# Output projection as seven block products, with the weights' low parts moved from GpSimd to VectorE

## The chip, the cores and the metric

The kernel runs on one core of a Trainium2 chip. The metric is the device time of one execution in microseconds, the median of three runs.

## What is computed

One decoder block: RMSNorm of x (512 tokens, 1024 channels), one input projection, a sparse-attention branch and a state-space branch, each gated and projected to 1024 channels, a merge of the two, one output projection, a residual and a final RMSNorm. The change lies in the last lines:

```python
branch_a = (o_nsa * jax.nn.silu(gate_nsa)) @ w_proj_nsa[l]
...
branch_b = (o_s5 * jax.nn.silu(gate_s5)) @ w_proj_s5[l]
mg_a, mg_b = jnp.split(mg, N_BRANCHES, axis=-1)
merged = jax.nn.sigmoid(mg_a) * branch_a + jax.nn.sigmoid(mg_b) * branch_b
x = x + merged @ w_out[l]
...
return rmsnorm(x, final_g)
```

## The kernel before

Every large product is made of three fp32r matmuls (mm3): each operand is split into a high part (rounded to fp32r) and a low part (what is left), and low x high, high x low and high x high are added in PSUM. Weights come in blocks of 128 x 1024 numbers. SP loads a block into one of three raw buffers (NRAW), ScalarE writes its high part into one of two slots (NSPLIT; split_hi, L794), GpSimd subtracts it from the whole, in four pieces of 256, to make the low part (L743). ScalarE may start on a block when TensorE is done with the block two places ahead (wait_used), SP when the low part of the block three places ahead is made.

The merge stage runs over four quarters dp, each of six blocks of 24 matmuls of 512 columns: pb (state-space branch, tiles B), two mgb (its gate, MB), pa (attention branch, A), two mga (MA). ScalarE takes the tanh of a gate (L1054); VectorE multiplies (L1915, L1920), adds the two branches (tile d of merged, channels on the partitions, 512 tokens wide) and splits the sum into m_hi (L1925) and m_lo (L1926).

The output projection takes merged as the stationary side and w_out as the moving side: WA0 to WA3 (512 of the 1024 output channels, one bank for each 128 tokens), then W2 and W3 (256 channels each, four and four groups of 256 columns). VectorE adds each result to x in r_sb (residual, L1936) and multiplies by the final gain (L1943), ScalarE sums squares (L1064), and after W3 the last part is done for each 128 tokens: root on ScalarE (L1081), inverse root on VectorE (L1511 to L1530), scaling (L1967, L1968 on VectorE, L1085 on ScalarE) and two output transfers of 256 KB. The order on each engine is written out by hand; engines wait on semaphores.

## Time and profile before

| | us |
|---|---|
| runs | 429.33, 428.94, 428.74; median 428.94 |
| profiled execution, its own time | 428.72 |
| its span, first to last instruction | 426.9 |
| busy: TensorE, VectorE, ScalarE, GpSimd | 410.9, 262.6, 203.9, 202.9 |
| merge stage, second to last quarter | 275.5 to 374.4 |
| output projection on TensorE | 374.4 to 420.8 |

Times in the rows count from the span's start. A matmul's row shows more than the distance to the next one, as matmuls overlap. PEld is TensorE's weight load, SPq a transfer issued by SP.

### The profile page before, as it was taken

The numbers are of one execution on the slowest core, as the hardware profiler recorded it, in microseconds if no ns is written. First come the engines' busy times: TensorE is split into PE (matmuls) and PEld (weight loads), VectorE is DVE, ScalarE is ACT, GpSimd is POOL, SyncE is SP. The second block draws the span as 40 slices with busy tenths as digits, with TensorE's granted clock in tenths as the row PEclk, the third lists the DMA queues.
The fourth block names the chain that finished last, engine by engine and source line by source line (L and its number), as shares of the span: only waits on it lengthen the run. The fifth ranks groups of instructions, "written<-read, shape, count | busy, mean of one in ns | idle before, by whom it ended". The sixth has DMA issues, their size and how long they took to land.

```text
span 426.9 us, 7481 instructions
## 1 busy us (share of the span) xinstructions
PE 410.9 (96%) x2768; PEld 338.6 (79%) x2768; DVE 262.6 (62%) x632; ACT 203.9 (48%) x401; POOL 202.9 (48%) x262
## 2 busy tenths in 40 slices
PE   5899999999999998999999999999999999999994
PEld 4688878888778886777787878788788788878994
DVE  2779999899989998998989601420321331331455
ACT  6744487823434668987766422222212222231533
POOL 0364452464269712236242565555665665565630
PEclk9999999999999999999999999999999999999998
DMA  8995992733932345101010137452243333233105
GB/s 288 156 255 160 156 268 60 215 78 99 267 82 47 99 85 166 51 1 51 2 51 27 24 94 271 139 132 78 77 111 89 97 99 100 98 99 100 49 6 192
DMA packets 72291, 48.23 MB, mean 113 GB/s; under 512 B 20912, under 2 KB 67648, under 8 KB 72256
## 3 DMA queue, kind: packets, MB, share of 16 engines
q1 hardware_dynamic: 71952, 47.43, 42.7%
q8 instruction: 22, 0.36, 0.4%
q10 hardware_dynamic: 304, 0.33, 0.2%
q14 instruction: 13, 0.11, 0.1%
HBM read 43.23 MB, written 4.19 MB: 111 GB/s over the span
## 4 chain that ended last, share of the span: by engine, by line
PE 55%; DVE 30%; SPq 4%; ACT 4%; issue 3%; POOL 1%; DMA 1%; DVEq 0%; POOLq 0%; ACTq 0%
PE bank L1095 16%; PE bank L1097 15%; PE bank L1096 15%; DVE bank L1508 6%; DVE X L1508 5%; PE bank L1378 3%; PE bank L1399 3%; PE bank L1360 2%; DVE prob L1855 2%; SPq L573 1%; DVE s5p L1508 1%; ACT prob L1005 1%; DVE pwt L1508 1%; DMA d_on_diagonal<-in_s_d 1%; DVE prob L1878 1%
## 5 line engine op out<-in xcount | busy, mean ns | idle before, releaser
L743 POOL TENSOR_TENSOR w_lo<-raw,w_hi 128x256 fp32r<-128x256 f32 (+2 forms) x220 | 165.3, 783 | 140.5 <-ACT w_hi L794 129.8
L1095 PE MATMUL bank<-hT_lo,w_hi 128*128 128x512 f32 x288 | 114.8, 399 | 1.3 <-DVE hT_lo L1548 1.1
L1097 PE MATMUL bank<-hT_hi,w_hi 128*128 128x512 f32 x288 | 112.3, 390 | 0.0
L1096 PE MATMUL bank<-hT_hi,w_lo 128*128 128x512 f32 x288 | 112.2, 390 | 0.0
L794 ACT ACTIVATE w_hi<-raw 128x1024 fp32r<-128x1024 f32 (+2 forms) x56 | 58.4, 1043 | 65.6 <-PE bank L1097 65.0
L1095 PEld LDWEIGHTS bank<-hT_lo,w_hi 128*128 128x128 f32 x288 | 54.1, 188 | 15.0 <-issue 3.0
L1097 PEld LDWEIGHTS bank<-hT_hi,w_hi 128*128 128x128 f32 x288 | 54.1, 188 | 11.6
L1096 PEld LDWEIGHTS bank<-hT_hi,w_lo 128*128 128x128 f32 x288 | 54.1, 188 | 10.3
L1005 ACT ACTIVATE prob<-prob,nmax 128x128 f32<-128x128 f32 (+2 forms) x64 | 35.1, 551 | 9.4 <-DVE nmax L1855 9.4
L1054 ACT ACTIVATE tmp<-bank 128x512 f32<-128x512 f32 x16 | 9.6, 597 | 60.0 <-PE bank L1097 57.5
L1920 DVE SCALAR_TENSOR_TENSOR tmp<-tmp,bank 128x512 f32<-128x512 f32 x8 | 5.5, 688 | 49.6 <-ACT tmp L1054 49.6
L1915 DVE SCALAR_TENSOR_TENSOR tmp<-tmp,bank 128x512 f32<-128x512 f32 x8 | 5.5, 688 | 47.3 <-ACT tmp L1054 37.5
L1855 DVE CUSTOM_DVE_ANT_0 prob<-bank,causal 128x128 f32<-128x128 f32 (+2 forms) x64 | 27.2, 486 | 3.7 <-PE bank L1360 3.6
L1878 DVE TENSOR_SCALAR prob<-prob,coef,gate 128x128 f32<-128x128 f32 (+2 forms) x64 | 28.1, 491 | 0.9
L1095 PE MATMUL bank<-w_lo,m_hi 128*128 128x256 f32 (+1 forms) x80 | 26.3, 329 | 0.9 <-POOL f_lo L743 0.6
L1096 PE MATMUL bank<-w_hi,m_lo 128*128 128x256 f32 (+1 forms) x80 | 26.1, 326 | 0.0
L1097 PE MATMUL bank<-w_hi,m_hi 128*128 128x256 f32 (+1 forms) x80 | 26.0, 325 | 0.0
L1378 PE MATMUL bank<-ident,prob 128*128 128x128 f32 x160 | 22.2, 277 | 1.2 <-DVE probT L1864 1.2
L1508 DVE TENSOR_TENSOR bank<-X,bank 128x512 f32<-128x512 f32 (+4 forms) x42 | 22.2, 528 | 1.5
L1378 PEld LDWEIGHTS bank<-ident,prob 128*128 128x128 f32 x160 | 17.8, 140 | 5.5 <-issue 2.2
L1399 PEld LDWEIGHTS bank<-probT,v_tok 128*64 128x64 f32 x288 | 16.4, 137 | 5.6 <-issue 4.1
L1508 DVE TENSOR_TENSOR X<-X,bank 128x256 f32<-128x256 f32 (+7 forms) x47 | 19.6, 416 | 1.6
(254 smaller groups left out, 744.4 us busy)
## 6 DMA issues: line engine op xcount, KB each, us to landing
raw<-in_w_in SPq DMA_DIRECT2D x28, 512.0 KB, 4.0
raw<-in_w_in SPq DMA_DIRECT2D x16, 256.0 KB, 3.9
raw<-in_w_out SPq DMA_DIRECT2D x8, 512.0 KB, 3.6
...
```

Source lines behind the costliest of these rows:

```text
L743: ins = nc.gpsimd.tensor_tensor(lo[:, ks, cs], whole[:, ks, cs], hi[:, ks, cs].bitcast(F32), ALU.subtract)
L794: nc.scalar.activation(split_views(name)[0], view(raw, k % NRAW, dims), ACT.Copy)\
L1005: nc.scalar.activation(pi, pi, ACT.Exp, scale=-1.0, bias=nmax[:, s % 4, g, k:k + 1], accum_out=den[:, s % 4, g, k:k + 1]).then_inc(e_done, 1)
L1054: drain(nc.scalar.activation(tmp[:, 0, :], bk(f"{kind}{d}")[:, :], ACT.Tanh, scale=0.5), f"{kind}{d}")
L1095: nc.tensor.matmul(dst, w[0], x[1], start=first, stop=False, skip_group_check=True)
L1096: nc.tensor.matmul(dst, w[1], x[0], start=False, stop=False, skip_group_check=True)
L1097: return nc.tensor.matmul(dst, w[0], x[0], start=False, stop=last, skip_group_check=True)
L1378: ins = nc.tensor.transpose(bk(job)[:, col:col + P], prob[:, w % 4, g, c + P * kt:c + P * kt + P], ident[:, :])
L1399: ins = nc.tensor.matmul(o[DH * g:DH * g + DH, P * at[0][0]:P * at[0][0] + n], v_tok[:, kt, b, DH * g:DH * g + DH], probT[:, 2 * (w % 2) + ...
L1508: link(V.tensor_tensor(o, x, y, op))
L1855: drain(V.tensor_tensor_reduce(prob[:, s % 4, g, c:c + n], bk(job)[:, c:c + n], causal[:, T - n:T], 1.0, 3.0e38, ADD, ALU.min, nmax[:, s % ...
L1878: V.tensor_scalar(pi, pi, coef[:, s % 4, g, k:k + 1], gate[:, i, HPG * g + r, 1 + b:2 + b], MUL, MUL)\
```

## The change

The output projection is cut into 2 x 2 blocks: merged into token halves and channel halves of 512, w_out into four blocks of 512 x 512 (b11, b12, b21, b22). Seven block products P1 to P7 (Winograd's form of Strassen's scheme) take the place of eight. Each is 256 tokens by 512 by 512: two token tiles t, four steps of channels, mm3: 24 matmuls of 512 columns. P3's second tile is cut into two of 256 columns. P1, P2 and P3 take plain blocks of w_out from the raw buffers, P5, P7, P6, P4 differences of blocks, which VectorE makes in place (right_combination, 128 x 1024 each, eight of them, from the second quarter on); SP loads the four blocks whole for that (1 MB each, w_out_block). On the left side stand merged tiles, and combinations of them: left_difference (instead of the right half of tiles 0 to 3), left_sums (four, in the last quarter and behind it) and s4. P6 accumulates in P1's banks, P4 in P7's, P3_0 in P5_0's, each after VectorE has added what stood there.

The low parts of all blocks from pb1 on are made by VectorE, one subtraction of 128 x 1024 each (low_after); so are those of the 14 pieces of w_out (low_part; each product has two pieces of 256 channels; their high parts by ScalarE in high_part). GpSimd's list ends before pb1. Merged tiles are kept whole until their combinations are made. Output tiles finish in the order 2, 3, 1, 0; what follows the last matmul is the addition of P3_1b, two inverse roots and two scalings on VectorE.

```diff
-    b += [(f"wa{n}", 1) for n in range(4)]
-    b += [(f"wo{q}_{h}", 1) for q in (2, 3) for h in range(2)]
+    b += [(f"wo{n}_{h}", 0) for n in ("11", "21", "22") for h in range(2)]
...
+PRODUCTS = ("P1", "P7", "P2", "P6", "P4", "P5", "P3")
+PIECE_PLACE = ("oT", "w0", "w1", "h0", "h1", "h2", "h3", "oT", "w0", "w1", "h0", "h1", "h2", "h3")
+PIECE_BEHIND = ("A7", "MA6", "MA7", "MA7", "MA7", "MA7", "MA7", "P1_1", "P1_1", "P7_1", "P7_1", "P2_1", "P2_1", "P6_1")
+FIRST_LOW_ON_VECTOR = "pb1"
...
+    for n, reads_of in (("P1", (1, 1)), ("P7", (1, 1)), ("P2", (1, 1)), ("P5", (1, 2))):
+        for t in range(2):
+            pj(f"{n}_{t}", reads_of[t])
+    for n, base, reads_n in (("P6", "P1", 3), ("P4", "P7", 1)):
+        for t in range(2):
+            use(f"{n}_{t}", jobs[f"{base}_{t}"][0], reads_n)
+    use("P3_0", jobs["P5_0"][0])
+    for n, base in (("P3_1a", "P2_0"), ("P3_1b", "P2_1")):
+        use(n, jobs[base][0])
...
+                if name in ("mgb2", "mgb3", "mga3", "mgb4"):
+                    if name == "mgb2":
+                        sp.wait_ge(f_split, 4)
+                    w_out_block((0, 2, 3, 1)[("mgb2", "mgb3", "mga3", "mgb4").index(name)])
+            for i in (2, 3, 1, 0):
+                if i != 1:
...
-            for j, name in enumerate(split_names):
+            for j, name in enumerate(split_names[:split_at[FIRST_LOW_ON_VECTOR]]):
...
+            def high_part(p):
+                product = PRODUCTS[p // 2]
+                if product in PLAIN:
+                    name = f"wo{PLAIN[product]}_{p % 2}"
+                    ac.wait_ge(raw_full[block_at[name] % NRAW], raw_count[name])
+                else:
+                    ac.wait_ge(t_made, 2 * COMBINED.index(product) + p % 2 + 1)
+                wait_fill(ac, PIECE_BEHIND[p])
+                nc.scalar.activation(piece_parts(p)[0], piece_whole(p), ACT.Copy).then_inc(piece_high, 1)
...
+            for p in range(7, 13):
+                high_part(p)
+            for k in range(4):
+                ac.wait_ge(s4_made, k + 1)
+                nc.scalar.activation(s4_hi[:, k, :], merged_whole[4 + k][:, 0:256], ACT.Copy).then_inc(s4_high, 1)
...
+            def piece_products(product, half, t, dst, cols, first, last):
+                p = 2 * PRODUCTS.index(product) + half
+                wait_piece_low(pe, p)
+                w = piece_parts(p)
+                for kk in range(2):
+                    ins = mm3(dst, left_side(product, 2 * half + kk, t), [v[:, kk, cols] for v in w],
+                              first and kk == 0, last and kk == 1)
+                return ins
+            every = slice(0, 512)
+            for product in ("P1", "P7"):
+                pe.wait_ge(m_split, 4)
+                for half in range(2):
+                    for t in range(2):
+                        job = f"{product}_{t}"
+                        if half == 0:
+                            open_bank(pe, job)
+                        ins = piece_products(product, half, t, bk(job)[:, :], every, half == 0, half == 1)
+                        if half == 1:
+                            fill(ins, job)
...
+            for product in ("P2", "P6", "P4", "P5"):
...
+                for t in range(2):
+                    job = f"{product}_{t}"
+                    open_bank(pe, job)
+                    for half in range(2):
+                        ins = piece_products(product, half, t, bk(job)[:, :], every, half == 0 and product in ("P2", "P5"), half == 1)
+                    fill(ins, job)
+            pe.wait_ge(s4_split, 4)
+            open_bank(pe, "P3_0")
+            for half in range(2):
+                ins = piece_products("P3", half, 0, bk("P3_0")[:, :], every, False, half == 1)
+            fill(ins, "P3_0")
+            for job, cols in (("P3_1a", slice(0, 256)), ("P3_1b", slice(256, 512))):
+                open_bank(pe, job)
+                for half in range(2):
+                    ins = piece_products("P3", half, 1, bk(job)[:, 0:256], cols, half == 0, half == 1)
+                fill(ins, job)
...
+                k, above, here = d - 4, merged_whole[d - 4], merged_whole[d]
+                s1, s2 = s_whole[:, 0, :], s_whole[:, 1, :]
+                tt(s1, above[:, 256:512], here[:, 256:512], ADD)
+                tt(s2, s1, above[:, 0:256], SUB)
+                split_sum(s_whole[:, :, :].rearrange("p a b -> p (a b)"), f_hi[:, k, :], f_lo[:, k, :]).then_inc(s_split, 1)
+                V.tensor_tensor(here[:, 0:256], here[:, 0:256], s2, SUB).then_inc(s4_made, 1)
+                ve.wait_ge(s_split, k + 1)
+                ve.wait_ge(s4_made, k + 1)
...
+                n = 2 * COMBINED.index(product)
+                left, right, blocks_read = dict(P5=(b12, b11, (0, 2)), P7=(b22, b12, (3,)), P6=(b22, b11, ()), P4=(b21, b22, (1,)))[product]
...
+                V.tensor_tensor(piece_whole(2 * PRODUCTS.index(product) + h), left[:, ks, :], right[:, ks, :], SUB).then_inc(t_made, 1)
...
+            def low_part(p):
+                (hi, lo), whole = piece_parts(p), piece_whole(p)
+                ve.wait_ge(piece_high, p + 1)
+                V.tensor_tensor(lo, whole, hi.bitcast(F32), SUB).then_inc(piece_low, 1)
...
+            def low_after(name):
+                j = split_at[name] + NSPLIT
+                if split_at[FIRST_LOW_ON_VECTOR] <= j < len(split_names):
+                    block_j = split_names[j]
+                    (hi, lo), whole = split_views(block_j), view(raw, block_at[block_j] % NRAW, wdims(block_j))
+                    ve.wait_ge(hi_done, j + 1)
+                    V.tensor_tensor(lo, whole, hi.bitcast(F32), SUB).then_inc(low_on_vector, 1)
...
             for dp in range(4):
+                if dp > 0:
+                    low_after(f"pb{dp}")
+                if dp == 3:
+                    wait_fill(ve, "B7")
+                    left_sums(4)
...
                                                  in1=bk(f"B{d}")[:, :], op0=ADD, op1=MUL), f"B{d}")
+                    if dp > 0:
+                        low_after(f"mgb{d}")
+                    if dp == 2:
+                        right_combination("P7", d % 2)
+                    if dp == 3:
+                        right_combination("P4", d % 2)
+                    if d == 6:
+                        left_sums(5)
+                low_after(f"pa{dp}")
+                if dp == 3:
+                    low_part(0)
...
-                    tt(tmp[:, 3, :], tmp[:, 3, :], tmp[:, 1 + d % 2, :], ADD)
-                    link(V.tensor_copy(m_hi[:, d, :], tmp[:, 3, :]))
-                    V.tensor_tensor(m_lo[:, d, :], tmp[:, 3, :], m_hi[:, d, :].bitcast(F32), SUB).then_inc(m_split, 1)
+                    low_after(f"mga{d}")
+                    whole = merged_whole[d]
+                    tt(whole, tmp[:, 3, :], tmp[:, 1 + d % 2, :], ADD)
+                    if d == 6:
+                        low_part(1)
+                    n = 256 if d < 4 else T
+                    ins = split_sum(whole[:, 0:n], m_hi[:, d, 0:n], m_lo[:, d, 0:n])
+                    if d < 4:
+                        ins = left_difference(d)
+                    ins.then_inc(m_split, 1)
...
+                    if dp == 1:
+                        right_combination("P5", d % 2)
+                    if dp == 2:
+                        right_combination("P6", d % 2)
+                    if d == 6:
+                        left_sums(6)
+            low_part(2)
+            low_part(3)
...
+            def add_product(job, i, cols, behind=()):
                 wait_fill(ve, job)
-                n, width = tiles.stop - tiles.start, cols.stop - cols.start
-                r2 = r_sb[:, tiles, cols]
-                V.scalar_tensor_tensor(out=r2, in0=bk(job)[:, 0:n * width].rearrange("p (i c) -> p i c", i=n), scalar=0.125,
-                                       in1=r2, op0=MUL, op1=ADD).then_inc(r_done, 1)
+                for other, n in behind:
+                    wait_read(ve, other, n)
+                r = r_sb[:, i, cols]
+                drain(V.scalar_tensor_tensor(out=r, in0=bk(job)[:, 0:cols.stop - cols.start], scalar=0.125, in1=r,
+                                             op0=MUL, op1=ADD), job)
...
+            left_sums(7)
+            low_part(4)
+            low_part(5)
+            ve.wait_ge(x_again, 16)
+            ve.wait_ge(gfin_in, 16)
+            for t in range(2):
+                add_product(f"P1_{t}", t, low)
...
+            for t in range(2):
+                add_product(f"P2_{t}", t, low, [(f"P1_{t}", 1)])
+            low_part(10)
+            low_part(11)
+            for k in range(4):
+                ve.wait_ge(s4_high, k + 1)
+                V.tensor_tensor(s4_lo[:, k, :], merged_whole[4 + k][:, 0:256], s4_hi[:, k, :].bitcast(F32), SUB).then_inc(s4_split, 1)
+            ve.wait_ge(fin_sq, 2)
+            times_gain(slice(0, 2), low)
+            for t in range(2):
...
+            low_part(12)
+            for t in range(2):
+                add_product(f"P4_{t}", 2 + t, low, [(f"P6_{t}", 1)])
+            low_part(13)
+            ve.wait_ge(fin_sq, 4)
+            mean_so_far(slice(0, NT), ssq4[:, :, 0])
+            add_product("P5_0", 2, high, [("P6_0", 2)])
...
+            add_product("P3_0", 0, high, [("P6_0", 3)])
+            scaled_by_gain(2, high, rms[:, 3, 2:3], y_high_ready[2])
+            add_product("P3_1a", 1, slice(512, 768), [("P5_1", 2)])
+            scaled_by_gain(3, high, rms[:, 3, 3:4], y_high_ready[3])
+            add_product("P3_1b", 1, slice(768, 1024), [("P5_1", 2)])
+            ve.wait_ge(fin_sq, 8)
+            V.scalar_tensor_tensor(out=fin_part[:, 0, 1:2], in0=ssq4[:, 1, 1:2], scalar=1.0 / D, in1=fin_part[:, 0, 1:2],
+                                   op0=MUL, op1=ADD).then_inc(part_done, 1)
+            ve.wait_ge(part_done, 3)
+            ts(fin_part[:, 1, 1:2], fin_part[:, 0, 1:2], -0.5, None, MUL)
+            inv_0 = inverse(1, 0, 1, 7)
+            inv = inverse(2, 1, 2, 9)
+            scaled_by_gain(1, high, inv, y_high_ready[1])
+            scaled_by_gain(0, high, inv_0, y_high_ready[0])
```

On VectorE, the end of tile 2's two branches in the second quarter. Before (rows from there to tile 3's end):

```order
L1920 SCALAR_TENSOR_TENSOR tmp<-tmp,bank5 128x512 [waits bank5_filled,bank7_drained]
L1508 TENSOR_TENSOR tmp<-tmp 128x512 [waits bank1_drained,bank5_drained]
L1925 CAST m_hi<-tmp 128x512 [waits dve_chain]
L1926 TENSOR_TENSOR m_lo<-tmp,m_hi 128x512 [waits dve_chain]
L1920 SCALAR_TENSOR_TENSOR tmp<-tmp,bank6 128x512 [waits bank6_filled,bank0_drained,merged_split]
```

Now (w_lo is a weight block's low part, m_2 the whole merged tile 2, s_whole a combination, b11 and b12 blocks of w_out):

```order
L2116 SCALAR_TENSOR_TENSOR tmp<-tmp,bank5 128x512 [waits bank5_filled,bank7_drained]
L2089 TENSOR_TENSOR w_lo<-raw,w_hi 128x1024 [waits w_hi_done,bank1_drained,bank5_drained]
L1640 TENSOR_TENSOR m_2<-tmp 128x512
L2045 CAST m_hi<-m_2 128x256 [waits dve_chain]
L2046 TENSOR_TENSOR m_lo<-m_2,m_hi 128x256 [waits dve_chain]
L1640 TENSOR_TENSOR s_whole<-m_2 128x256
L2045 CAST m_hi<-s_whole 128x256 [waits dve_chain]
L2046 TENSOR_TENSOR m_lo<-s_whole,m_hi 128x256 [waits dve_chain]
L2074 TENSOR_TENSOR b11<-b12,b11 128x1024 [waits w_out_12_in,w_out_11_in,merged_split]
```

A low part of 1024 stands ahead of the addition, the splitting is done in two halves with a difference between them, and a block difference follows.

On VectorE, the output projection from the last merged tile to the first additions. Before:

```order
L1920 SCALAR_TENSOR_TENSOR tmp<-tmp,bank6 128x512 [waits bank6_filled,bank0_drained,merged_split]
L1508 TENSOR_TENSOR tmp<-tmp 128x512 [waits bank2_drained,bank6_drained]
L1925 CAST m_hi<-tmp 128x512 [waits dve_chain]
L1926 TENSOR_TENSOR m_lo<-tmp,m_hi 128x512 [waits dve_chain]
L1936 SCALAR_TENSOR_TENSOR r_sb<-bank1,r_sb 128x512 [waits gfin_in,bank1_filled,x_again,merged_split]
L1936 SCALAR_TENSOR_TENSOR r_sb<-bank2,r_sb 128x512 [waits bank2_filled]
L1936 SCALAR_TENSOR_TENSOR r_sb<-bank3,r_sb 128x512 [waits bank3_filled]
L1936 SCALAR_TENSOR_TENSOR r_sb<-bank4,r_sb 128x512 [waits bank4_filled]
L1943 TENSOR_TENSOR r_sb<-r_sb,gfin 128x2x512 [waits final_squares] x2
```

Now (hT, oT, w: places that hold the 14 pieces; f_hi, f_lo: left combinations):

```order
L2046 TENSOR_TENSOR m_lo<-tmp,m_hi 128x512 [waits dve_chain]
L2080 TENSOR_TENSOR w_lo<-b12,w_hi 128x1024 [waits piece_high_done,merged_split]
L2080 TENSOR_TENSOR hT_lo<-b12,hT_hi 128x1024 [waits piece_high_done]
L1640 TENSOR_TENSOR s_whole<-m_3,tmp 128x256
L1640 TENSOR_TENSOR s_whole<-s_whole,m_3 128x256 [waits dve_chain]
L2045 CAST f_hi<-s_whole 128x512 [waits dve_chain]
L2046 TENSOR_TENSOR f_lo<-s_whole,f_hi 128x512 [waits dve_chain]
L2061 TENSOR_TENSOR tmp<-tmp,s_whole 128x256
L2080 TENSOR_TENSOR hT_lo<-raw,hT_hi 128x1024 [waits piece_high_done,s4_made,merged_combination_split]
L2080 TENSOR_TENSOR hT_lo<-raw,hT_hi 128x1024 [waits piece_high_done]
L2148 SCALAR_TENSOR_TENSOR r_sb<-bank1,r_sb 128x512 [waits bank1_filled,gfin_in,x_again]
L2148 SCALAR_TENSOR_TENSOR r_sb<-bank2,r_sb 128x512 [waits bank2_filled]
```

Where the additions followed the last split at once, two low parts, a left_sums and two more low parts stand between.

On VectorE, after the last matmul. Now (bank6 is P3_1b's):

```order
L2226 SCALAR_TENSOR_TENSOR fin_part<-ssq4,fin_part 128x1 [waits final_squares]
L1643 TENSOR_SCALAR fin_part<-fin_part 128x1 [waits final_part_done]
L1643 TENSOR_SCALAR rms<-ssq4,fin_part 128x1 [waits final_squares,dve_chain]
L1656 RECIPROCAL rms<-rms 128x1 [waits final_sqrt,dve_chain]
L1646 SCALAR_TENSOR_TENSOR rms<-rms 128x1 [waits dve_chain]
L1662 SCALAR_TENSOR_TENSOR rms<-rms 128x1 [waits dve_chain]
L1643 TENSOR_SCALAR rms<-ssq4,fin_part 128x1 [waits final_squares,final_root]
L1656 RECIPROCAL rms<-rms 128x1 [waits final_sqrt,dve_chain]
L1646 SCALAR_TENSOR_TENSOR rms<-rms 128x1 [waits dve_chain]
L1662 SCALAR_TENSOR_TENSOR rms<-rms 128x1 [waits dve_chain]
L2175 SCALAR_TENSOR_TENSOR r_sb<-r_sb,rms,gfin 128x512 [waits final_root]
L2175 SCALAR_TENSOR_TENSOR r_sb<-r_sb,rms,gfin 128x512
```

Before, the last 128 tokens had one such chain and two scalings of 256; now two chains stand one behind the other, and two scalings of 512.

## Rows read from the trace of the kernel before

**Rows 1.** The page's part 1: busy us (share of the span) and instructions.
```profile
PE 410.9 (96%) x2768; PEld 338.6 (79%) x2768; DVE 262.6 (62%) x632; ACT 203.9 (48%) x401; POOL 202.9 (48%) x262
```

**Rows 2.** Table by stage: us, busy us (count) by engine, granted clock, DMA share, GB/s.
```profile
300.00:320.00 20.00, 19.93 (x88) 16.11 (x88) 6.67 (x8) 4.50 (x6) 11.91 (x15) 1.00 0.33 83
376.00:396.00 20.00, 20.00 (x90) 16.45 (x89) 4.56 (x6) 4.66 (x5) 12.26 (x16) 1.00 0.31 104
```

**Rows 3.** Timeline of TensorE in the output projection: start, us, engine, line, operation.
```profile
374.41 0.50 PE L1095 MATMUL bank<-w_lo,m_hi 128*128 128x512 f32 x1
...
374.99 0.39 PE L1097 MATMUL bank<-w_hi,m_hi 128*128 128x512 f32 x1
...
396.35 0.28 PE L1095 MATMUL bank<-w_lo,m_hi 128*128 128x256 f32 x1
...
401.98 0.28 PE L1097 MATMUL bank<-w_hi,m_hi 128*128 128x256 f32 x1
...
420.68 0.28 PE L1097 MATMUL bank<-f_hi,m_hi 128*128 128x256 f32 x1
```

**Rows 4.** Timeline of ScalarE, then VectorE, about two merge blocks and the stage's end.
```profile
281.27 1.06 ACT L794 ACTIVATE w_hi<-raw 128x1024 fp32r<-128x1024 f32 x1 [4.29 <-PE bank L1097]
...
374.43 0.60 ACT L1054 ACTIVATE tmp<-bank 128x512 f32<-128x512 f32 x1 [3.90 <-PE bank L1097]
374.92 1.05 ACT L794 ACTIVATE w_hi<-raw 128x1024 fp32r<-128x1024 f32 x1
...
369.62 0.69 DVE L1920 SCALAR_TENSOR_TENSOR tmp<-tmp,bank 128x512 f32<-128x512 f32 x1 [10.19 <-ACT tmp L1054]
...
375.12 0.69 DVE L1920 SCALAR_TENSOR_TENSOR tmp<-tmp,bank 128x512 f32<-128x512 f32 x1 [2.06 <-ACT tmp L1054]
375.84 0.69 DVE L1508 TENSOR_TENSOR tmp<-tmp 128x512 f32<-128x512 f32 x1
```

**Rows 5.** Groups by line and shape on VectorE: count, busy us, mean ns, idle.
```profile
L1926 DVE TENSOR_TENSOR m_lo<-tmp,m_hi 128x512 fp32r<-128x512 f32 x8 | 8.8, 1106 | 0.3
...
L1925 DVE CAST m_hi<-tmp 128x512 fp32r<-128x512 f32 x8 | 6.8, 847 | 0.3
...
L1908 DVE CAST z_hi<-z 128x512 fp32r<-128x512 f32 x4 | 1.5, 419 | 0.0
...
L1543 DVE TENSOR_TENSOR w_lo<-raw,w_hi 128x512 fp32r<-128x512 f32 x1 | 0.7, 686 | 0.0
```

**Rows 6.** Timeline of GpSimd: low parts, first without VectorE beside them, then with.
```profile
265.75 2.82 POOL L743 TENSOR_TENSOR w_lo<-raw,w_hi 128x256 fp32r<-128x256 f32 x4 [2.62 <-ACT w_hi L794]
271.61 3.75 POOL L743 TENSOR_TENSOR w_lo<-raw,w_hi 128x256 fp32r<-128x256 f32 x4 [3.04 <-ACT w_hi L794]
```

**Rows 7.** Timeline of VectorE: neighbours in the attention and in the output projection.
```profile
204.28 0.69 DVE L1864 COPY probT<-bank 128x512 f32<-128x512 f32 x1
204.88 0.68 DVE L1841 TENSOR_TENSOR tmp<-bank,tmp 128x512 f32<-128x512 f32 x1
...
410.31 1.23 DVE L1943 TENSOR_TENSOR r_sb<-r_sb,gfin 128x1024 f32<-128x1024 f32 x1 [0.98 <-ACT z L1064]
411.46 0.16 DVE L1508 TENSOR_TENSOR fin_part<-ssq 128x4 f32<-128x4 f32 x1
```

**Rows 8.** Timeline of VectorE after TensorE's last matmul.
```profile
420.99 0.42 DVE L1936 SCALAR_TENSOR_TENSOR r_sb<-bank,r_sb 128x256 f32<-128x256 f32 x1
422.00 0.21 DVE L1511 TENSOR_SCALAR rms<-ssq,fin_part 128x1 f32<-128x1 f32 x1 [0.58 <-ACT qr L1064]
...
423.04 0.35 DVE L1967 TENSOR_SCALAR r_sb<-r_sb,rms 128x256 f32<-128x256 f32 x1
423.30 0.48 DVE L1968 SCALAR_TENSOR_TENSOR r_sb<-r_sb,rms,gfin 128x256 f32<-128x256 f32 x1
```

**Rows 9.** Table by stage, two stretches of the second quarter's loads.
```profile
262.50:265.00 2.50, 2.50 (x12) 2.07 (x12) 0.00 (x0) 0.39 (x1) 0.63 (x1) 1.00 0.94 341
272.50:275.00 2.50, 2.50 (x12) 2.06 (x11) 1.53 (x2) 0.00 (x0) 2.50 (x4) 1.00 0.01 3
```

More of the change, by code:

```diff
@@ new lines, in _ @@
+            left_sums(7)
[5 more added lines that the diff above has]
+                add_product(f"P1_{t}", t, low)
+            low_part(6)
+            low_part(7)
+            for t in range(2):
+                add_product(f"P7_{t}", 2 + t, high)
+            low_part(8)
+            low_part(9)
+            for t in range(2):
+                add_product(f"P2_{t}", t, low, [(f"P1_{t}", 1)])
@@ new lines, in _ @@
+            low_part(10)
[5 more added lines that the diff above has]
+            times_gain(slice(0, 2), low)
+            for t in range(2):
+                add_product(f"P6_{t}", 2 + t, low)
+                add_product(f"P6_{t}", 2 + t, high, [(f"P7_{t}", 1)])
+                add_product(f"P6_{t}", t, high)
```

316 lines of the change are left out of this document (176 added, 140 removed).

## Prediction

> **What bounds the kernel now.** I read the page's busy shares first. TensorE is busy for 96% of the span and no other engine for more than 62% [rows 1], so a change counts where it shortens TensorE's own work, makes TensorE wait, or lengthens what follows its last matmul. The table by stage shows both stages that the change touches full of matmuls: in the merge stage 88 in 20 us, with VectorE busy for 6.67 us and GpSimd for 11.91 us; in the output projection 90 in 20 us, VectorE at 4.56 [rows 2]. The granted clock is 1.00 in both. In the timeline a matmul's "busy" 0.39 us overlaps its neighbours; what counts is the distance between starts: from 374.99 to 396.35 us 94 steps, 0.2272 us for 512 columns; from 396.35 to 401.98 us 47 steps, 0.1198 us for 256 [rows 3]. The projection begins at 374.41 us, and its last matmul's slot ends at 420.68 + 0.12 = 420.80 us: 46.39 us.
>
> **The change, part by part.**
>
> *Matmuls.* Before: 96 wide (21.81 us) and 192 narrow (23.00 us), together 44.81; the other 1.58 us are late starts. After: seven products of 24 wide ones, of which 12 are cut into 24 narrow: 156 x 0.2272 + 24 x 0.1198 = 38.32 us. The first two steps, from 374.41 to 374.99 us, are 0.13 us slower than that; kept, 38.45 us. **TensorE: -7.94 us**, if it finds all its operands.
>
> *Low parts on VectorE in the merge stage.* A block is 24 wide matmuls, 5.45 us. Its high part on ScalarE starts when the block two places ahead of it is done, so it must be split within the 5.45 us of the block between. Counted from that block's first start (374.41), the tanh starts 0.02 us later and the high part 0.51, and it takes 1.05 [rows 3, 4]. The subtraction: of two SBUF operands, 1024 wide, the trace has 1.23 us [rows 7]; 512 wide 0.69 [rows 5]. With one operation of VectorE ahead of it that is 0.51 + 1.05 + 0.69 + 1.23, with the handing over some 3.7 us of 5.45: 1.7 to spare. In the last quarter VectorE has per block at most 0.69, a low part 1.15, a combination of w_out 1.15 and a left_sums 2.45 (prices below): 5.44 us, all its time, but it does the low part first and the others behind it. What was 11.91 us of GpSimd's time in 20 [rows 2] costs the path nothing either way; if VectorE's queue runs over, some tenths of a microsecond. I take 0. ScalarE's six more high parts and four small ones stand in a stage where it is busy for 4.66 us in 20 [rows 2]: 0 too.
>
> What the subtraction costs beside GpSimd is another thing: a 512-wide cast is 0.847 us there and 0.419 alone, a subtraction 1.106 and 0.686 [rows 5], and GpSimd's own series is 3.75 us beside VectorE and 2.82 alone [rows 6]. From the second quarter on GpSimd has nothing left to do, so I use the undisturbed values. The Trainium skill (Perfetto Trace Analysis, Optimizing Scalar/DVE Operations) speaks against the move: GpSimd and VectorE share a read port of SBUF, so shifting operations between the two might not help. By that rule the low parts keep the disturbed price, which is the slower case among the rivals (434.8 us); by the rows it is the sum below.
>
> *VectorE in the output projection.* Here the cover may run out. Independent operations of VectorE start 0.08 us before the one ahead has ended (410.31 + 1.23 against 411.46; 204.28 + 0.69 against 204.88) [rows 7], one that reads its result 0.03 to 0.04 us after it (375.12 + 0.69 against 375.84) [rows 4]. So 1024 wide takes 1.15 us in a row, 512 wide 0.61, 256 wide 0.34. Before, merged tile 6 starts at 369.62 us and tile 7 at 375.12, when its tanh is there [rows 4]. After, tile 6 costs 0.73 + 0.73 + a low part 1.15 + 0.46 + 0.73 (a cast is 0.42) and left_sums (0.46 + 0.46 + 0.46 + 0.61 + 0.46 = 2.45), 6.25 us: tile 7 starts at 375.87. From there to the addition of P5_0, which frees bank 7 for P3_0, stand: tile 7 itself 2.65; 12 low parts 13.80; left_sums 2.45; 14 additions 8.54; four 256-wide low parts 1.36; a multiplication by the gain 1.15; two small ones 0.41; the last addition 0.69: 31.05 us, to 406.92. TensorE comes to P3_0 at 374.41 + 0.13 + 144 x 0.2272 = 407.25. The margin is 0.33 us in 31; one per cent of VectorE's durations is as much. The same sum for the first half of P7 gives 375.87 + 2.65 + 1.23 = 379.75 against 380.0. Bounds: 0 (durations as read) and 1.2 us (5% more). **I take +0.40**, nearer the lower end, since the durations repeat to some ns in the rows.
>
> *The end.* Before, VectorE's last addition starts 0.19 us after TensorE's end and its last operation ends at 423.30 + 0.48 = 423.78: 2.98 us [rows 8]. After: 0.19, addition 0.34, two small ones 0.41, two inverse roots one behind the other (one is 423.04 - 422.00 = 1.04, of which 0.18 are a wait for ScalarE's root; without it 0.86 and some handing over, 0.91) 1.82, two 512-wide scalings (the one of 256 with three operands is 0.48, so 0.75; 0.67 and 0.75) 1.42: 4.18. **+1.20 us.** Then the outputs: 3.12 us from VectorE's end to the span's end for two transfers of 256 KB; after, four are under way and the last is issued one SP issue later. Below, 0; above, two more transfers at the slowest full pace, 341 GB/s [rows 9], 1.5 us. **I take +0.60.**
>
> *Transfers.* 3 MB more pass through SP's queue. Two blocks of 1 MB stand among the loads that follow x and the gain; that backlog ended by 272.5 us, at 341 GB/s where it was longest [rows 9]. At that pace two blocks more end at 278.7 us, at half of it at 284.8, and pa1's own 512 KB, the first load behind both, 3.1 later. ScalarE needs it one block after 281.27 us, at 286.7 [rows 4], and has 1.7 us to spare. I take 0 by both.
>
> *Sum.* -7.94 + 0.40 + 1.20 + 0.60 = -5.74. The profiled execution took 428.72 us, so 422.98; it lies 0.22 under the median of the runs, 428.94, so **423.2 us**.
>
> **Rivals.**
>
> *VectorE sets the pace of the projection.* If the 32 operations that I let start 0.08 us early must each wait as dependent ones do, because a semaphore stands before nearly all, the chain grows by 32 x 0.12 = 3.84 us, TensorE waits 3.5 us at P3 instead of 0.4, and the time is 426.3. Against it: in the attention the operation at 204.88 us, which has semaphores of two engines ahead of it, starts 0.09 us before the end of the one at 204.28 [rows 7].
>
> *Slower: VectorE pays the disturbed price by itself.* If the 1.106 us of m_lo is not GpSimd's doing but that of ScalarE and TensorE at work on the same tiles, 13 operations of 1024 are 1.99 instead of 1.23 us, 9.9 us in all, and the two 512-wide subtractions, the two casts and the four small low parts 2.5 together: 12.4 us more. TensorE waits 12.0 us at P3, and the time is 434.8. It decides from 6.1 us of wait on, that is from some 1.65 us for one low part in a row. For it: all eight m_lo lie at 1.1 us [rows 5]. Against it: GpSimd's series is stretched at just those places [rows 6], and undisturbed rows exist [rows 5, 7].
>
> *Late loads in the second quarter.* At 40% of that pace, 136 GB/s, the two blocks take 15.4 us, to 287.9, and pa1's load 3.9 more: ScalarE is 5.1 us late, TensorE 3.4 by the 1.7 to spare: 426.6. Against it: the backlog of before went at more than twice that.
>
> *The saving is not there.* The products use banks that VectorE must first read, P6's three times. If each of the seven starts 0.8 us late, 5.7 us are given back: 428.9. Against it: an addition is 0.61 us, and a bank comes back four products later, or two.
>
> **How the numbers follow.** The sum: 0.70. VectorE sets the pace by several us: 0.17; the margin is that thin. Late loads: 0.05. Given back: 0.03. Slower: 0.05. A measurement of this kernel tells about 0.2%, 0.86 us. Faster by more: 0.70 + 0.17 + 0.05 = 0.92; same 0.03; slower 0.05. The range: below, no stall and no dearer outputs, 423.2 - 1.0 = 422.2, less 0.2 for the gaps in the roots, 422.0; above, the cases at 426.3 and 426.6, so 426.6. It leaves out the last two cases, 0.08, and some of the edges.
>
> **What would show it.** Right: wide starts 0.227 us apart throughout the projection, which lasts 38.5 to 39 us; VectorE nearly without a gap from some 369 us to TensorE's end; 1024-wide low parts at 1.23 us and casts at 0.42; a tail of 7.9 us (4.2 + 3.7). Wrong: a late start at a P piece that names VectorE's low part, of over 1.2 us; a low part of over 1.5 us; a late start of over 0.5 us in the merge stage; a tail over 9 us.

## The result, and the profile after

The changed kernel takes 421.66 us (median of four runs, 421.57 to 421.85) against 428.91 us before: a ratio of 0.983, interval 0.9818 to 0.9842, 7.25 us less. The forecast was 423.2 us, 422.0 to 426.6. The direction was right; the time lies 0.34 us below the range.

The two profiled executions, cut at the same five events of the program, stand like this (a stage begins with its first matmul, TensorE ends where the last narrow matmul's slot of 0.12 us does):

| us | before | after | difference | forecast |
|---|---|---|---|---|
| up to the merge stage | 247.87 | 248.21 | +0.34 | 0 |
| merge stage | 126.54 | 125.31 | **-1.23** | **0** |
| projection on TensorE | 46.39 | 38.57 | -7.82 | -7.94 + 0.40 |
| from there to VectorE's end | 2.98 | 4.10 | +1.12 | +1.20 |
| from there to the span's end | 3.12 | 3.81 | +0.69 | +0.60 |
| outside the span | 1.82 | 1.85 | +0.03 | 0 |
| profiled execution | 428.72 | 421.85 | -6.87 | -5.74 |

The first line is scatter: the profiled executions of both kernels and of the experiments, all with the same program up to there, reach the merge stage between 247.81 and 248.23 us. It is of the size to explain why the profiled execution lies 0.19 us above its median and that of before 0.19 below; no run separates it. What the forecast lacked stands in the second line.

The table by stage of the kernel before, its last four stretches the later merge quarters and the projection (columns as in [rows 2]):

```profile
275.46:308.45 32.99, 32.93 (x144) 26.89 (x145) 8.04 (x10) 8.30 (x11) 18.83 (x24) 1.00 0.36 96
308.45:341.45 33.00, 32.92 (x144) 26.88 (x145) 8.04 (x10) 8.31 (x11) 18.82 (x24) 1.00 0.36 96
341.45:374.41 32.96, 32.94 (x144) 26.87 (x144) 8.05 (x10) 8.27 (x10) 18.83 (x24) 1.00 0.33 96
374.41:420.80 46.39, 45.46 (x288) 41.15 (x288) 17.81 (x37) 18.05 (x38) 22.67 (x28) 1.00 0.24 80
```

The same of the changed kernel:

```profile
275.60:308.24 32.64, 32.64 (x145) 27.03 (x144) 14.84 (x23) 8.31 (x10) 0.00 (x0) 1.00 0.60 180
308.24:340.88 32.64, 32.64 (x145) 27.03 (x144) 19.43 (x25) 8.32 (x10) 0.00 (x0) 1.00 0.35 97
340.88:373.52 32.64, 32.64 (x145) 27.03 (x144) 24.11 (x33) 9.26 (x11) 0.00 (x0) 1.00 0.40 112
373.52:412.09 38.57, 38.50 (x181) 32.03 (x179) 37.33 (x60) 21.36 (x39) 0.00 (x0) 1.00 0.08 29
```

A quarter is 144 matmuls. It now takes 32.64 us, 0.2267 us for each, with not one late start; before, 0.32 to 0.36 us more. GpSimd's 18.83 us have gone from each quarter. In the projection VectorE is busy for 37.33 of 38.57 us. The granted clock is 1.00 in all of them.

Where the 0.3 us of a quarter stood is seen in TensorE's timeline at the second quarter's head, of the kernel before:

```profile
275.00 0.39 PE L1097 MATMUL bank<-hT_hi,w_hi 128*128 128x512 f32 x1
275.46 0.47 PE L1095 MATMUL bank<-f_lo,w_hi 128*128 128x512 f32 x1
275.77 0.39 PE L1096 MATMUL bank<-f_hi,w_lo 128*128 128x512 f32 x1
```

and of the changed kernel:

```profile
275.38 0.39 PE L1216 MATMUL bank<-hT_hi,w_hi 128*128 128x512 f32 x1
275.60 0.39 PE L1214 MATMUL bank<-f_lo,w_hi 128*128 128x512 f32 x1
275.83 0.39 PE L1215 MATMUL bank<-f_hi,w_lo 128*128 128x512 f32 x1
```

Before, two steps of 0.46 and 0.31 us stand where 0.227 is usual: 0.31 us lost. It is the same at 308.45 and 341.45 us, and at 374.41 us 0.30 (0.41 and 0.34). Such a pair of long steps is called a late start below. After, there is none. GpSimd's series for that block ended at 271.61 + 3.75 = 275.36 us [rows 6], 0.1 us before the late matmul.

VectorE's timeline of the changed kernel, at tiles 6 and 7, at P7's first low part, at P5_0's addition and behind the last matmul:

```profile
368.91 0.69 DVE L2116 SCALAR_TENSOR_TENSOR tmp<-tmp,bank 128x512 f32<-128x512 f32 x1 [2.56 <-ACT tmp L1141]
...
375.18 0.69 DVE L2116 SCALAR_TENSOR_TENSOR tmp<-tmp,bank 128x512 f32<-128x512 f32 x1
375.91 0.69 DVE L1640 TENSOR_TENSOR tmp<-tmp 128x512 f32<-128x512 f32 x1
376.64 0.43 DVE L2045 CAST m_hi<-tmp 128x512 fp32r<-128x512 f32 x1
377.10 0.69 DVE L2046 TENSOR_TENSOR m_lo<-tmp,m_hi 128x512 fp32r<-128x512 f32 x1
377.82 1.22 DVE L2080 TENSOR_TENSOR w_lo<-b,w_hi 128x1024 fp32r<-128x1024 f32 x1
...
405.20 0.69 DVE L2148 SCALAR_TENSOR_TENSOR r_sb<-bank,r_sb 128x512 f32<-128x512 f32 x1
...
412.29 0.42 DVE L2148 SCALAR_TENSOR_TENSOR r_sb<-bank,r_sb 128x256 f32<-128x256 f32 x1
...
414.78 1.41 DVE L2175 SCALAR_TENSOR_TENSOR r_sb<-r_sb,rms,gfin 128x512 f32<-128x512 f32 x2
```

The cast is 0.43 us, the subtraction 0.69, where they were 0.847 and 1.106 [rows 5]; a low part of 1024 is 1.22. From tile 6 at 368.91 us on VectorE waits nowhere for longer than 0.25 us. And TensorE's timeline in the projection, at P7's head, at P3_0 and at the last narrow matmul:

```profile
378.74 0.39 PE L1216 MATMUL bank<-w_hi,m_hi 128*128 128x512 f32 x1
379.19 0.47 PE L1214 MATMUL bank<-w_lo,m_hi 128*128 128x512 f32 x1
379.50 0.40 PE L1215 MATMUL bank<-w_hi,m_lo 128*128 128x512 f32 x1
...
406.50 0.39 PE L1214 MATMUL bank<-hT_lo,oT_hi 128*128 128x512 f32 x1
...
411.97 0.28 PE L1216 MATMUL bank<-hT_hi,oT_hi 128*128 128x256 f32 x1
```

Its one late start is at P7 (0.45 + 0.31 in place of two of 0.227: 0.31 us); P7's first low part ended at 377.82 + 1.22 = 379.04. P3_0 came on time: its bank was free at 405.20 + 0.69 = 405.89, 0.61 us ahead.

### The profile page after: what moved, and what is told of

It reads as the page before. It is cut to its first block, busy times and chain, and to the rows that moved or that the text cites. A ratio compares the mean times of both kernels' runs of the same rounds, so it can differ in the third digit from the quotient of the medians.

```text
span 420.0 us, 7286 instructions
## 1 busy us (share of the span) xinstructions
PE 403.4 (96%) x2660; PEld 330.4 (79%) x2660; DVE 318.8 (76%) x712; ACT 209.5 (50%) x404; POOL 119.9 (29%) x158
## 4 chain that ended last, share of the span: by engine, by line
PE 55%; DVE 31%; SPq 5%; ACT 3%; issue 3%; DMA 1%; DVEq 0%
PE bank L1214 16%; PE bank L1216 15%; PE bank L1215 15%; DVE bank L1640 6%; DVE X L1640 5%; PE bank L1497 3%; PE bank L1518 3%; PE bank L1479 2%; DVE prob L1987 2%; SPq L636 1%; DVE s5p L1640 1%; ACT prob L1079 1%; DVE pwt L1640 1%; DVE prob L2010 1%; DMA d_on_diagonal<-in_s_d 1%
## 5 line engine op out<-in xcount | busy, mean ns | idle before, releaser
L819 POOL TENSOR_TENSOR w_lo<-raw,w_hi 128x256 fp32r<-128x256 f32 (+2 forms) x120 | 85.2, 741 | 83.1 <-ACT w_hi L868 72.4
L868 ACT ACTIVATE w_hi<-raw 128x1024 fp32r<-128x1024 f32 (+2 forms) x49 | 51.0, 1041 | 46.4 <-PE bank L1216 45.8
L2089 DVE TENSOR_TENSOR w_lo<-raw,w_hi 128x1024 fp32r<-128x1024 f32 x18 | 22.0, 1225 | 13.9 <-ACT w_hi L868 13.8
L1518 PE MATMUL bank<-probT,v_tok 128*64 128x128 f32 (+1 forms) x288 | 19.9, 287 | 0.0
L1996 DVE COPY probT<-bank 128x384 f32<-128x384 f32 (+1 forms) x24 | 14.3, 596 | 4.2 <-PE bank L1497 4.2
```

Of the source, the lines that this page charges most:

```text
L819: ins = nc.gpsimd.tensor_tensor(lo[:, ks, cs], whole[:, ks, cs], hi[:, ks, cs].bitcast(F32), ALU.subtract)
L868: nc.scalar.activation(split_views(name)[0], view(raw, k % NRAW, dims), ACT.Copy)\
L1518: ins = nc.tensor.matmul(o[DH * g:DH * g + DH, P * at[0][0]:P * at[0][0] + n], v_tok[:, kt, b, DH * g:DH * g + DH], probT[:, 2 * (w % 2) + ...
L2089: V.tensor_tensor(lo, whole, hi.bitcast(F32), SUB).then_inc(low_on_vector, 1)
```

## The experiments

Two questions: where do the 1.2 us of the merge stage come from, and what sets the end now, TensorE or VectorE? The first run puts the low parts back, with the seven products:

```diff
-            first = split_at[FIRST_LOW_ON_VECTOR]
+            first = len(split_names)
...
-            for j, name in enumerate(split_names[:split_at[FIRST_LOW_ON_VECTOR]]):
+            for j, name in enumerate(split_names):
...
-                if split_at[FIRST_LOW_ON_VECTOR] <= j < len(split_names):
+                if len(split_names) <= j < len(split_names):
```

> The changed kernel with the low parts of all merge blocks back on GpSimd, in four pieces of 256; seven products as they are. Theory A (before, GpSimd's stretched series of 3.75 us was ready 0.1 us too late at the head of each merge quarter, and the move took these late starts away): TensorE starts late by 0.3 us again at pb1, pb2 and pb3, the three heads cost 0.93 us, and VectorE's disturbed casts and subtractions may put some tenths on top: 422.6 us or more, against 421.7 for the changed kernel. Rival B (those gaps belong to the start of a quarter, whoever makes the low part): 421.5 to 421.9, with gaps or without as the changed kernel has them.

Measured: 424.25 us, ratio to the kernel before 0.989 (0.9876 to 0.9903), 2.6 us more than the changed kernel. Rival B is out. But the places are others than theory A said: at pb1, pb2 and pa2 only one step is long (0.31 us, 0.08 lost each), at pb3 1.28 us are lost and at pa3 0.78. The timelines at pb3's head, of GpSimd, VectorE and TensorE in this run:

```profile
337.65 4.71 POOL L819 TENSOR_TENSOR w_lo<-raw,w_hi 128x256 fp32r<-128x256 f32 x4 [3.04 <-ACT w_hi L868]
...
338.99 1.11 DVE L2046 TENSOR_TENSOR m_lo<-m,m_hi 128x512 fp32r<-128x512 f32 x1
340.13 1.65 DVE L2074 TENSOR_TENSOR b<-b 128x1024 f32<-128x1024 f32 x1
...
341.04 0.39 PE L1216 MATMUL bank<-hT_hi,w_hi 128*128 128x512 f32 x1
342.46 0.47 PE L1214 MATMUL bank<-f_lo,w_hi 128*128 128x512 f32 x1 [1.03 <-issue]
```

GpSimd's series takes 4.71 us where VectorE splits a tile and makes a block difference beside it, and ends at 342.36, 0.1 us before TensorE's late start; the difference itself takes 1.65 us instead of 1.22. So the move counts for 2.6 us in the changed kernel: with the new VectorE work beside it GpSimd would be later still.

The next two leave the old projection and move low parts alone. The edit of both, of which one has the four names and the other all 20 from pb1 to wa1:

```diff
+ON_VECTOR = ("pb1", "pb2", "pb3", "wa0")
...
             for j, name in enumerate(split_names):
+                if name in ON_VECTOR:
+                    continue
...
+            def low_after(name):
+                j = split_at[name] + NSPLIT
+                if j < len(split_names) and split_names[j] in ON_VECTOR:
...
+                    V.tensor_tensor(lo, whole, hi.bitcast(F32), SUB).then_inc(low_on_vector, 1)
...
+                    low_after(f"mga{d}")
                     tt(tmp[:, 3, :], tmp[:, 3, :], tmp[:, 1 + d % 2, :], ADD)
```

> The kernel before, with four low parts alone moved to VectorE: pb1, pb2, pb3 and wa0, each one subtraction of 128 x 1024 ahead of the addition of the even merged tile. Theory A: the four late starts (two steps of 0.46 and 0.31 us in place of two of 0.227, so 0.31 us at each) go: 428.9 - 1.2 = 427.7 us. Rival B (the gap is not GpSimd's): 428.9 within 0.2.

Measured: 428.92 us, ratio 0.9998 (0.999 to 1.0007). Theory A in this form fell. The heads of the quarters are on time, but the late start stands one block further on, at mgb2, where the kernel before has none. GpSimd and TensorE of this run:

```profile
277.25 3.80 POOL L752 TENSOR_TENSOR w_lo<-raw,w_hi 128x256 fp32r<-128x256 f32 x4 [8.48 <-ACT w_hi L803]
...
280.64 0.39 PE L1106 MATMUL bank<-f_hi,w_hi 128*128 128x512 f32 x1
281.10 0.50 PE L1104 MATMUL bank<-hT_lo,w_hi 128*128 128x512 f32 x1
281.44 0.40 PE L1105 MATMUL bank<-hT_hi,w_lo 128*128 128x512 f32 x1
```

The series of the next block stands beside the odd tile's split and ends at 281.05, just as late against its block. In the kernel before, the first late start had pushed that block back by the same 0.3 us, so nothing was seen there.

> The kernel before, with the low parts of all blocks from pb1 to wa1 on VectorE, the old projection in eight block products. Theory A: the 16 low parts more than in the run with four had time to spare on GpSimd too, so the same 427.7 us within 0.2. Rival (VectorE's price does matter elsewhere): under 427.4 or over 428.1. Rival B: 428.9.

Measured: 427.46 us, ratio 0.9965 (0.9952 to 0.9977), a little less than theory A's 427.7, and no late start in the merge stage. The move alone, in the old kernel, is worth 1.5 us.

The next leaves every operation where it was and adds a wait:

```diff
+                    if d % 2 == 0:
+                        ve.wait_ge(lo_done, split_at[f"mga{d}"] + NSPLIT + 1)
                     link(V.tensor_copy(m_hi[:, d, :], tmp[:, 3, :]))
```

> The kernel before, low parts on GpSimd, and one wait more: VectorE splits an even merged tile (cast and subtraction) only when GpSimd's low part of the next quarter's first block is made. Theory A (GpSimd's series is stretched by VectorE's two operations beside it): the series shortens from 3.75 us to about 3.0, it ends before TensorE needs it, the four late starts go, 427.7 us. Rival C (3.75 us is what a series costs in this stage, whoever runs beside it): series still at 3.75, 428.9 us or more.

Measured: 428.84 us, ratio 1.0 (0.9991 to 1.0009). The mechanism is as theory A had it, the time is not: GpSimd's series of the quarter's first block takes 3.11 us instead of 3.75, the one behind it still 3.79, and the late start (0.46 and 0.34 us at 281.27) is again one block further on. From these two came theory A2: two blocks in a row are late alike, and the first hides the second. The next two runs try it from both sides. The first has the edit above with eight names, pb1 to pb3, mgb2, mgb4, mgb6, wa0 and wa1; the second makes the wait for odd tiles too:

```diff
+                    ve.wait_ge(lo_done, split_at[f"mga{d}"] + NSPLIT + 1)
                     link(V.tensor_copy(m_hi[:, d, :], tmp[:, 3, :]))
```

> The kernel before, with eight low parts on VectorE: pb1 to pb3 and wa0 as in the run with four, and the block behind each, mgb2, mgb4, mgb6 and wa1. Theory A2 (formed after the run with four: two blocks in a row are late by the same amount, as GpSimd's series of both stands beside a tile's split; the first one's late start hides the second's, so that only taking both away pays): no late start left in the merge stage, 427.5 us, as with all 20 on VectorE (427.46). Rival D (lateness goes on from block to block until the whole row is moved): late starts one block further on, 428.9.

> The kernel before, low parts all on GpSimd; VectorE splits every merged tile, not the even ones alone, only when GpSimd's series beside it is done. Theory A2: both series in a row take 3.1 us instead of 3.75 to 3.79, no late start at the heads of the merge quarters or one block behind them, 427.5 us without any operation moved. Rival C2 (the two blocks are late for want of another engine too): 428.5 or more.

Measured: 427.35 us, ratio 0.9963 (0.995 to 0.9977), and 427.44 us, ratio 0.9965 (0.9952 to 0.9977). Neither has a late start in the merge stage. GpSimd and VectorE of the second:

```profile
272.00 3.10 POOL L743 TENSOR_TENSOR w_lo<-raw,w_hi 128x256 fp32r<-128x256 f32 x4 [3.04 <-ACT w_hi L794]
277.43 3.16 POOL L743 TENSOR_TENSOR w_lo<-raw,w_hi 128x256 fp32r<-128x256 f32 x4 [2.34 <-ACT w_hi L794]
...
275.20 0.43 DVE L1926 CAST m_hi<-tmp 128x512 fp32r<-128x512 f32 x1 [2.78 <-POOL w_lo L743]
```

Eight subtractions moved are worth what 20 are, and a wait on VectorE without any move is worth the same: the 1.5 us are the price of the two engines working side by side at eight places.

The second question. One operation more on VectorE ahead of P5_0's addition; and P7's first low part sooner:

```diff
-            low_part(13)
+            low_part(13, again=1)
...
+                for _ in range(again):
+                    link(V.tensor_tensor(lo[:, 0:1, :], whole[:, 0:1, :], hi[:, 0:1, :].bitcast(F32), SUB))
```

```diff
+                    if d == 7:
+                        low_part(2)
...
-            low_part(2)
             low_part(3)
```

> The changed kernel with one operation more on VectorE ahead of P5_0's addition: half of the last low part (128 x 512, 0.69 us) made twice. Theory E (VectorE has no gap of over 0.2 us from tile 6 at 368.9 us to the end, so its row sets the end as much as TensorE does): 0.5 to 0.7 us more, 422.2 to 422.4, and the tail behind TensorE's last matmul grows or TensorE waits at P3. Rival F (the prediction's view: TensorE sets the end, and VectorE has 0.5 us to spare at P3_0, 405.89 against 406.50 us): 0.2 us more at most, 421.9 or less.

> The changed kernel with P7's first low part put ahead of the last tile's split on VectorE, so that it is ready 1.1 us sooner. The late start at P7 (two steps of 0.45 and 0.31 us, 0.30 us in all) goes by either theory. Theory E (VectorE's row sets the end): the end stays, 421.5 to 421.7, TensorE ends 0.3 us sooner and VectorE's last addition starts where it did. Rival F (TensorE sets the end): 0.3 us less, 421.3 to 421.4.

Measured: 422.36 us, ratio to the kernel before 0.9847 (0.9833 to 0.986), 0.70 us more than the changed kernel for an operation that is 0.72 us in the row; and 421.62 us, ratio 0.9828 (0.9814 to 0.9841), 0.04 less. Both as theory E had it. In the first, TensorE also waits at P3_0, as the bank comes free later (405.94 + 0.69 = 406.63). Its VectorE and TensorE:

```profile
405.94 0.69 DVE L2150 SCALAR_TENSOR_TENSOR r_sb<-bank,r_sb 128x512 f32<-128x512 f32 x1
...
413.05 0.42 DVE L2150 SCALAR_TENSOR_TENSOR r_sb<-bank,r_sb 128x256 f32<-128x256 f32 x1
...
406.25 0.39 PE L1216 MATMUL bank<-hT_hi,f_hi 128*128 128x512 f32 x1
406.73 0.47 PE L1214 MATMUL bank<-hT_lo,oT_hi 128*128 128x512 f32 x1
```

The last addition starts at 413.05 instead of 412.29, though TensorE ended at 412.45. In the second run TensorE has no late start and is done 0.52 us sooner (last matmul at 411.45; 0.19 of it is that execution's earlier arrival at the merge stage), but the last addition starts at 412.13, which the earlier arrival accounts for:

```profile
409.08 0.17 DVE L1656 RECIPROCAL rms<-rms 128x2 f32<-128x2 f32 x1 [0.49 <-ACT rms L1179]
...
412.13 0.42 DVE L2149 SCALAR_TENSOR_TENSOR r_sb<-bank,r_sb 128x256 f32<-128x256 f32 x1
```

VectorE's row sets the end in both runs, but only by a little. In both executions its reciprocal in the first root chain waits 0.49 us for ScalarE's root, longer than in the changed kernel, and in the second, counted from the merge stage's start, the chain ends 0.17 us later for it, while the row up to there runs as before. So TensorE's 0.3 us might have brought up to some 0.15 without that wait; what the runs show is that neither engine has more than that to spare against the other.

So work was taken off VectorE's row, onto GpSimd, which has nothing to do by then. First the scalings of tiles 2 and 3:

```diff
+            pl.wait_ge(fin_sq, 6)
+            for i in (2, 3):
+                for c in (slice(512, 768), slice(768, 1024)):
+                    nc.gpsimd.tensor_tensor(r_sb[:, i, c], r_sb[:, i, c], gfin[:, c], ALU.mult).then_inc(high_gain, 1)
+            pl.wait_ge(root_done, 1)
+            pl.wait_ge(high_gain, 4)
+            for i in (2, 3):
+                nc.gpsimd.tensor_scalar(r_sb[:, i, 512:1024], r_sb[:, i, 512:1024], rms[:, 3, i:i + 1], None, ALU.mult).then_inc(y_high_ready[i], 1)
...
-            scaled_by_gain(2, high, rms[:, 3, 2:3], y_high_ready[2])
...
-            scaled_by_gain(3, high, rms[:, 3, 3:4], y_high_ready[3])
+            inv_0 = inverse(1, 0, 1, 7)
...
+            scaled_by_gain(0, high, inv_0, y_high_ready[0])
...
-            for i in (2, 3, 1, 0):
+            for i in (2, 3, 0, 1):
```

> The changed kernel with the two scalings of the upper halves of output tiles 2 and 3 taken from VectorE's row (2 x 0.66 us between P3_0's and P3_1b's additions) and given to GpSimd, which has nothing to do then (gain in pieces of 256, then the root); in the room, VectorE makes tile 0's inverse root ahead of the last addition and tile 0's scaling while ScalarE squares tile 1's last part, and tile 0's outputs go before tile 1's. Theory E (VectorE's row sets the end): VectorE ends some 1.2 us sooner, at 415.0 us, and with two transfers in flight at the end instead of four the rest shortens from 3.8 to 3.1 us: 419.8 us. Rival G (GpSimd beside it slows VectorE's operations by as much as is taken off): 421.0 or more.

The next run has this edit, the gains of the lower halves on GpSimd too, and P7's low part sooner, as above:

```diff
+            for first in (0, 2):
+                pl.wait_ge(fin_sq, first + 2)
+                pl.wait_ge(part_done if first else s4_split, 1 if first else 4)
+                for i in (first, first + 1):
+                    for c in (slice(0, 256), slice(256, 512)):
+                        ins = nc.gpsimd.tensor_tensor(r_sb[:, i, c], r_sb[:, i, c], gfin[:, c], ALU.mult)
+                        ins.then_inc(rg_done, 1)
...
-            times_gain(slice(0, 2), low)
...
-            times_gain(slice(2, 4), low)
```

> The run before, and on top of it P7's first low part ahead of the last tile's split, and both multiplications of the lower halves by the gain (2 x 1.15 us of VectorE) on GpSimd, started when VectorE adds from PSUM banks, whose additions were 0.69 us beside GpSimd and without it. Theory E: VectorE reaches P5_1's additions when TensorE does, 0.2 to 0.4 us sooner, and TensorE's 0.3 us of P7 come through now: 419.4 us. Rival G: VectorE's additions or GpSimd's own row (some 11 us) end later than that, 419.8 or more.

Measured: 422.35 us, ratio 0.9847 (0.9833 to 0.986), and 421.76 us, ratio 0.9834 (0.982 to 0.9847). Both missed: 2.5 and 2.4 us above what was expected. VectorE at the first root chain of the first of them, and GpSimd:

```profile
408.34 0.16 DVE L2226 SCALAR_TENSOR_TENSOR rms<-ssq,fin_part 128x2 f32<-128x2 f32 x1 [0.19 <-ACT tmp L1168]
408.53 0.67 DVE L1654 TENSOR_SCALAR rms<-rms 128x2 f32<-128x2 f32 x1
409.24 0.17 DVE L1667 RECIPROCAL rms<-rms 128x2 f32<-128x2 f32 x1
409.44 1.14 DVE L1651 TENSOR_TENSOR rms<-rms 128x2 f32<-128x2 f32 x2
410.62 0.67 DVE L1673 SCALAR_TENSOR_TENSOR rms<-rms 128x2 f32<-128x2 f32 x1
...
412.80 0.21 DVE L1654 TENSOR_SCALAR rms<-ssq,fin_part 128x1 f32<-128x1 f32 x1 [0.46 <-ACT tmp L1168]
...
413.91 0.42 DVE L2159 SCALAR_TENSOR_TENSOR r_sb<-bank,r_sb 128x256 f32<-128x256 f32 x1
...
408.45 2.82 POOL L860 TENSOR_TENSOR r_sb<-r_sb,gfin 128x256 f32<-128x256 f32 x4 [139.59 <-ACT tmp L1168]
```

The same chain in the changed kernel ends with:

```profile
409.69 0.16 DVE L1662 SCALAR_TENSOR_TENSOR rms<-rms 128x2 f32<-128x2 f32 x1
```

Four operations on two numbers a partition take 0.57 to 0.67 us where they took 0.16 to 0.18: about as long as one of GpSimd's four, 0.705 us. The reciprocal between them stays at 0.17. The chain ends at 411.29 instead of 409.85. Behind it tile 0's inverse root, now ahead of the last addition, waits 0.46 us for ScalarE's squares and 0.18 more for its root, so that this addition starts at 413.91, though TensorE ended at 412.03: the gain is gone. How much of it each of the two took, no run separates. The last run keeps the gains of the lower halves on GpSimd, which end before the first root, P7's low part and the order of the outputs; the scalings of tiles 2 and 3 are VectorE's again, and tile 0's inverse root stands behind the last addition:

```diff
             inv_0 = inverse(1, 0, 1, 7)
+            scaled_by_gain(0, high, inv_0, y_high_ready[0])
             inv = inverse(2, 1, 2, 9)
             scaled_by_gain(1, high, inv, y_high_ready[1])
-            scaled_by_gain(0, high, inv_0, y_high_ready[0])
```

> The changed kernel with P7's first low part ahead of the last tile's split, both multiplications of the lower halves by the gain on GpSimd while VectorE adds from PSUM, the four scalings of the upper halves back on VectorE, and tile 0 scaled and sent ahead of tile 1; GpSimd is silent from 406.5 us on, before the first inverse root. Theory E with what the two runs before showed of GpSimd (an operation on a 128 x 2 tile took 0.57 to 0.67 us beside it instead of 0.17): the first root chain is back at 1.5 us, VectorE ends 0.5 to 0.8 us sooner than in the changed kernel, and one tile's transfers are out before the last: 420.4 to 420.9 us. Rival (the row behind the last matmul sets the end by itself): 421.4 or more.

Measured: 420.52 us (420.40 to 420.59), ratio 0.9806 (0.9792 to 0.9819), as expected: 1.1 us below the changed kernel, 8.3 below the kernel before. VectorE and GpSimd of this run:

```profile
396.21 3.67 DVE L2157 SCALAR_TENSOR_TENSOR r_sb<-bank,r_sb 128x512 f32<-128x512 f32 x6
...
411.55 0.42 DVE L2157 SCALAR_TENSOR_TENSOR r_sb<-bank,r_sb 128x256 f32<-128x256 f32 x1 [0.35 <-PE bank L1224]
...
414.72 0.75 DVE L2184 SCALAR_TENSOR_TENSOR r_sb<-r_sb,rms,gfin 128x512 f32<-128x512 f32 x1
...
396.46 2.83 POOL L861 TENSOR_TENSOR r_sb<-r_sb,gfin 128x256 f32<-128x256 f32 x4 [127.92 <-DVE oT_lo L2206]
```

The six additions from PSUM take 3.67 us beside GpSimd, as without it in the changed kernel, and GpSimd's series 2.83, as alone. Now VectorE waits for TensorE at the last addition (0.35 us). Of the 1.1 us this relief of the two engines is the smaller part: counted from the merge stage's start (247.81 us here, 248.21 in the changed kernel), the last addition starts 0.34 us sooner and VectorE ends (414.72 + 0.75 = 415.47) 0.32 sooner. From there to the span's end it takes 3.1 us instead of 3.8, with tile 0's outputs sent ahead of tile 1's last operation; no run changes that order alone.

## Why the prediction was wrong, step by step

**The step that failed is the price of GpSimd's work in the merge stage**: "What was 11.91 us of GpSimd's time in 20 costs the path nothing either way; ... I take 0." The trace has -1.23 us there, and the moves in the old kernel are worth 1.5 to 1.65. I had looked at GpSimd's share of the stage, 60%, and at the list of waits, where TensorE has none in the merge stage. But a deadline is met or missed block by block. The row for it was among those quoted: 271.61 + 3.75 us [rows 6] is 275.36, and TensorE needed the block at 275.00 + 0.227 = 275.23. With GpSimd's 2.82 us alone it would have been there at 274.43. Four late blocks can be read from the trace of before; four more, each right behind one of them, showed only when the first four were cured (428.92 and 428.84 us). With the measured -1.23 in that place the sum would have come to 422.0 us, the lower end of the range; the rest, 0.28 us, is the projection, 38.57 us instead of 38.45 with the 0.40 of P3.

**The range** held nothing for a gain in that stage: its lower end took off the wait and the outputs' price alone.

**The rule that I weighed** (the Trainium skill, Perfetto Trace Analysis, Optimizing Scalar/DVE Operations: moving work between GpSimd and VectorE might not help, as they share a read port) I used for the slower rival alone, as a price that stays. The runs came out the other way: the move helped by 1.5 us in the old kernel, by 2.6 in the new one, since it left one engine where two stood in each other's way. The 1.106 us of a subtraction went to 0.69 with GpSimd silent; that rival is out. Closer to the case is the Trainium skill, SBUF — State Buffer, SBUF: two separate sides: the pair of ports that VectorE and GpSimd share is locked by one instruction for its whole length, and the other waits; for VectorE this holds for instructions with two inputs in SBUF, beside a GpSimd operation that reads SBUF, and for those in a two-port mode. The small operations of two inputs, 0.57 to 0.67 us against 0.16 to 0.18, agree with that, as do the reciprocal, of one input, at 0.17, and the additions, with one operand in PSUM, which nothing held up. That the one-input operation of 0.67 us (L1654) ran in a two-port mode no run shows.

**Matmuls**: -7.94 us, right. 38.32 us worked out; 38.57 measured, with one late start of 0.31.

**VectorE in the projection**: its prices were right (1.22, 0.69, 0.42 to 0.43). The row from tile 7 to P5_0's addition took 375.18 to 405.89 = 30.71 us against 31.05. The wait of 0.40 at P3 didn't come, as the margin was 0.61 us instead of 0.33; instead 0.31 came at P7, where I had 379.75 against 380.0 us. TensorE began the projection 0.89 us sooner than I had it and without the 0.13 us of slow first steps, VectorE's tile 7 came only 0.69 sooner, which turned 0.25 us to spare into 0.08 of lateness.

**What sets the end** I had as TensorE, with a tail behind it. It is VectorE's row as much: 0.72 us more on it cost 0.70, 0.31 less on TensorE brought 0.04. At the last addition both came out level: VectorE's row was free at 411.49 + 0.74 = 412.23 us, TensorE's result was to be had at 412.09 + 0.19 = 412.28. So the tail's length (4.10 against 4.18, and 3.81 against 3.72) was right all the same.

**Rivals.** "VectorE sets the pace" at 426.3 us is out as it was worked out: its reason was that operations would not overlap, and two low parts in a row take 2.36 us, not 2.5. That VectorE's row has next to nothing to spare at the end is true all the same. Late loads: no late start in the second quarter. The saving not there: no product started late for a bank; the one late start, at P7, was for a low part.
